# Start of the expert stages: the second gather behind the first, half of the third pair's weights behind the first tile, and fewer dummy products

### What does this kernel compute?

```python
def hierarchical_moe(xn, w_rg, b_rg, w_re, b_re, w_gate, w_up, w_down):
    ...
    for g in range(N_EXPERT_GROUPS):
        h = jax.nn.silu(jnp.einsum('bsd,edf->bsef', xn, w_gate[g])) * jnp.einsum('bsd,edf->bsef', xn, w_up[g])
        y = y + jnp.einsum('bsef,efd->bsd', h * combine[:, :, g, :, None], w_down[g])
    return y
```

### Which lines change?

Three things. GpSimd issues the gather of the second pair's tile only when that of the first has landed. SyncE issues the second half of the third pair's gate and up weights only when TensorE has transposed the first tile, now in layer 1 as well. The dummy products ahead of the first tile are 30 instead of 46 in layer 0 and 26 instead of 34 in layer 1.

```diff
@@ SyncE
                 load_gate_up(l, 2, 0)
-                if l == 0:
-
-                    sp.wait_ge(s_xp, 1)
+                sp.wait_ge(s_xp, pair(l, 0))
                 load_gate_up(l, 2, 1)
@@ GpSimd
                 for i in range(2):
+                    if i:
+
+                        pool.wait_ge(s_xg[0], 16 * buffer_fill(l, 0))
                     gather_rows(xg[i], gather_at[:, i:i + 1]).then_inc(s_xg[i], 16)
@@ TensorE
-                keep_warm(46 if l == 0 else 34, bank(0))
+                keep_warm(30 if l == 0 else 26, bank(0))
                 transpose_pair(0)
```

### Where does the old version spend its time?

How to read it: one execution, slowest core, us unless ns; L and a number is a source line. 1 busy time by engine, 2 the same in 40 slices (tenths; PEclk the granted TensorE clock), 3 DMA queues, 4 the chain that set the end, 5 groups by cost and what they waited for, 6 DMA issues and landing times.

```text
span 876.8 us, 10314 instructions
## 1 busy us (share of the span) xinstructions
PE 786.5 (90%) x3985; PEld 374.6 (43%) x3985; DVE 248.8 (28%) x559; ACT 244.6 (28%) x587; POOL 99.2 (11%) x165
## 2 busy tenths in 40 slices
PE   7999999999999989997887888899899998796975
PEld 6544544455455643332332333397333332232321
DVE  1022328566462351111011111454411111110106
ACT  5321436554344411211111111364012211111101
POOL 2000000000002510111001101040111111101000
PEclk9999999999999999999898999999999998899998
DMA  7997130300002959999999999998599999999985
GB/s 258 236 310 296 44 96 1 97 1 1 1 1 72 421 222 336 416 421 420 421 420 419 419 409 401 362 419 354 236 394 419 419 419 421 422 417 415 407 312 221
DMA packets 75968, 258.09 MB, mean 294 GB/s; under 512 B 28049, under 2 KB 29585, under 8 KB 55952
## 3 DMA queue, kind: packets, MB, share of 16 engines
q1 hardware_dynamic: 66992, 241.16, 70.3%
q0 software_dynamic: 8928, 16.27, 5.0%
HBM read 247.44 MB, written 26.21 MB: 312 GB/s over the span
## 4 chain that ended last, share of the span: by engine, by line
PE 77%; DMA 7%; DVE 6%; issue 5%; ACT 3%; SPq 2%; DVEq 0%; POOLq 0%
PE ps L1919 24%; PE ps L1644 11%; PE ps L1933 10%; PE ps L1796 6%; PE ps L1913 3%; DMA w_pair<-in_w_exp_up_dram 3%; PE ps L1709 3%; PE ps L1609 3%; DMA rest<-in_w_exp_down_dram 2%; PE ps L1852 2%; PE ps L1721 2%; PE ps L1864 2%; PE ps L2052 2%; PE ps L1626 2%; SPq L449 1%
## 5 line engine op out<-in xcount | busy, mean ns | idle before, releaser
L1919 PE MATMUL ps<-w_pair,tmp 128*64 128x512 f32 x704 | 173.2, 648 | 41.4 <-issue 26.5
L1919 PEld LDWEIGHTS ps<-w_pair,tmp 128*64 128x64 f32 x704 | 56.1, 149 | 144.6 <-issue 129.6
L1644 PE MATMUL ps<-w_pair,norm 128*128 128x512 f32 (+1 forms) x256 | 98.7, 545 | 0.4 <-ACT norm L827 0.4
L1112 DVE TENSOR_TENSOR tmp<-tmp,ps 128x256 f32<-128x256 f32 x32 | 13.5, 421 | 293.4 <-ACT tmp L997 293.4
L997 ACT ACTIVATE tmp<-ps 128x256 f32<-128x256 f32 x32 | 12.3, 383 | 270.8 <-PE ps L1919 270.8
L1933 PE MATMUL ps<-w_pair,tmp 128*64 128x512 f32 x336 | 76.7, 598 | 2.1 <-ACT tmp L1000 2.0
L1919 PE MATMUL ps<-norm,tmp 128*64 128x512 f32 x320 | 72.6, 607 | 4.8 <-issue 3.0
L1644 PEld LDWEIGHTS ps<-w_pair,norm 128*128 128x128 f32 x256 | 48.2, 190 | 47.4 <-issue 44.6
L684 POOL DMA_INDIRECT expert_rows<-tmp x30 | 30.0, 1001 | 327.5 <-DVE tmp L1511 327.5
L1796 PE MATMUL ps<-w_pair,norm 128*128 128x512 f32 x128 | 58.0, 593 | 0.0
L992 ACT ACTIVATE tmp<-ps,gains 128x128 f32<-128x128 f32 x128 | 36.5, 368 | 58.8 <-PE ps L1913 58.8
(11 more groups left out here) (243 smaller groups left out, 832.6 us busy)
## 6 DMA issues: line engine op xcount, KB each, us to landing
w_pair<-in_w_exp_gate_dram SPq DMA_DIRECT2D x44, 1024.0 KB, 17.8
w_pair<-in_w_exp_up_dram SPq DMA_DIRECT2D x44, 1024.0 KB, 23.4
w_pair<-in_w_exp_down_dram SPq DMA_DIRECT2D x38, 1024.0 KB, 24.6
rest<-in_w_exp_down_dram SPq DMA_DIRECT2D x22, 1024.0 KB, 23.2
norm<-in_w_exp_gate_dram SPq DMA_DIRECT2D x20, 1024.0 KB
norm<-in_w_exp_up_dram SPq DMA_DIRECT2D x20, 1024.0 KB
w_pair<-in_w_in_dram SPq DMA_DIRECT2D x4, 2048.0 KB, 14.4
norm<-expert_rows SPq DMA_DIRECT2D x16, 512.0 KB, 8.3
```

The costliest lines, as they stand in the source:

```text
L1644: ins = mm(bank(4 + i % 4)[:, 0:n], xT[:, k, b * P:(b + 1) * P], w[:, k, :], start=(k == 0), stop=(k == KD - 1))
L1919: ins = mm(bank(2)[64 * a:64 * a + 64, :], xgT[:, k, 64 * a:64 * a + 64], gu[w][:, a, :, k * FE:(k + 1) * FE], start=(k == 0), stop=(k == ...
```

### How fast was the old version?

| | |
|---|---|
| time, median of 3 runs | 877.62 us (876.82 to 878.22) |
| time of the profiled execution | 878.53 us |
| its span | 876.8 us |
| TensorE busy with products | 786.5 us (90%) |
| VectorE, ScalarE, GpSimd busy | 248.8, 244.6, 99.2 us |
| bytes moved by DMA, mean rate | 258.09 MB, 294 GB/s |
| rate from 621 to 623 us, and from 700 to 780 us | 430 and 420 GB/s |
| all 32 gathers, issue to landing, min/median/max | 4.0/10.1/12.3 us |
| the 3 gathers issued from 604 to 632 us, median | 4.5 us |
| first weight issue of layer 1's fourth pair | at 633.23 us |
| first pair's gate and up products, each layer | 7.09 us |

### What did the forecast say?

The prediction took TensorE to set the pace at the start of both expert stages. Its terms, 3.1 + 1.2 = 4.3 us off 877.6, gave 873.3 us, range 871.9 to 876.0.

### What happened to the run time?

Run time stayed within half a per cent, down by 0.46%.

The changed kernel takes 874.47 us (median of 6 runs, 870.81 to 875.53), the kernel before 877.82 us beside it (6 runs, 876.82 to 879.6). The ratio is 0.9954, 95% interval 0.9936 to 0.9973: 2.4 to 5.6 us off. A ratio of 0.9954 is 4.0 us, somewhat more than the 3.35 us between the medians. The forecast was 873.3 us.

A forecast was written before the change was run, and what follows sets the result against it.

The forecast's parts named there:

- The price of a dummy: Ahead of the first tile's transposes: 46 dummies from 315.09 to 324.83 in layer 0, so about 0.21 us each.
- layer 0: Start of its expert stage: sixteen fewer dummies give 3.4 us, taken as 3.1 because the gather's receipt may come late.
- Layer 1: Start of its expert stage: eight fewer dummies give 1.7 us, taken as 1.2; gather and dummies end near 625.4.
- The second gather: Both layers: it leaves about 4 us later, but is wanted only after the first pair's 7.09 us of products.
- the strongest way to a slower kernel: Second gather lands in 12.3 us against 9.4, losing 2.9 us per layer; layer 1 gains near zero: about 879 us.
- The moved 2 MB: Layer 1: weights costing 5 us at 420 GB/s fall into a hole from 627 to 631, before weights at 633.23.
- The gain is kept: After the stage starts: later weight issues wait for TensorE's products, so transfer-bound stretches (700 to 780) shift and keep the gain.
- two terms: The stage-start gains: 3.1 us in layer 0 and 1.2 us in layer 1, together 4.3 us.

### Why the prediction held, and where it was off

**The main cause.** The gain is the dummy products (products on constants whose results are not used) taken off TensorE's path ahead of the first tile of both expert stages. With only their number reduced, 46 to 30 and 34 to 26, the kernel took 872.89 us against 877.31 us, and with both changes of order added 874.47 against 877.82; with only the two waits added and the old numbers, 878.1 us, a ratio of 1.0008 (0.9995 to 1.002). With 32 more in each layer than before it took 890.14 us. Time follows the number of dummies both ways.

**The price of a dummy, and layer 0.** The prediction took 0.21 us for each and 3.1 us for layer 0, holding 0.3 back for a late receipt. Sixteen fewer made the stretch from the first dummy to the transposes 9.74 - 6.28 = 3.46 us shorter, 0.216 each. The gather, landed 4.4 us after its issue at 315.73, was there at 320.1, ahead of the transposes at 320.45, and held nothing up: the 0.3 us held back were not lost. The Trainium skill, TensorE: Matmul & The Clock Gate, in the section "Wait — 56ns, not 53.3ns?", gives 215.7 ns from one product of 512 columns to the next at the full clock; the trace agrees, with 216 ns.

**Layer 1.** The prediction gave it 1.2 of 1.7 us. It put the first gather's landing at 625.8 on the old trace, by a median of 4.5 us over three gathers, and expected it near the end of 26 dummies, 625.4, once the moved weights were out of its way. The first gather itself had taken 5.2 us, to 626.5, so more stood in the way than the prediction read, and more came off. This term was undersized: the start became 1.72 us shorter. With 2 MB fewer of weights on the queues the gather, issued at 616.56, landed in 3.3 us and not in 5.2, at 619.9 and so ahead of the transposes at 620.57. That the weights were what held it is shown: with the dummies alone reduced, it took 4.9 us, TensorE's weight loads waited 1.07 us for it, and the start gained only 0.88 us; with the weights moved as well and both gathers issued together it took 3.2 us, and the start gained 1.71 us. That these 0.83 us also reach the end is not shown, as the times of these kernels are too close to tell. The Trainium skill, DMA: Bandwidth & Descriptors, section "Queues, rings and completion order", says that each DMA engine takes packets in turn from the queues that have work. That fits a gather slowed beside weights at 428 GB/s, but no run here looked at single packets. Weights beside it do not explain every landing: in layer 0 the first gather took 4.3 to 4.6 us in every kernel, with only 53 and 103 GB/s on the queues behind its issue after the change, and why it took longer there than the 3.3 us of layer 1 stays open.

**The second gather.** It was said to leave later and still be in time, and the strongest way to a slower kernel was that it would take 12.3 us to land against 9.4 us from its issue to its need. (The 879 us given for that case are a slip: 877.6 less 3.1 to 3.4 in layer 0, nothing in layer 1, and twice 2.9 on top make 880.0 to 880.3.) It was issued at 320.91 and 620.61 and took 5.7 and 3.4 us; the second tile's transposes came at 329.95 and 630.07 with no wait for a DMA. So the wait did not come. It did meet the moved weights, which were issued 0.8 us behind it in layer 0 and 1.2 us in layer 1, while it was still on its way. The third gather of layer 1, issued at 622.6, shared the queues with them: it took 8.8 us, against 4.5 before, and was in time too, for the third tile's transposes at 639.48.

**The moved 2 MB.** It was said to fall into a hole before the next weights. They were issued from 621.85, and the next weights at 626.75. At 191 GB/s from 622 to 624 and 434 from 624 to 626, some 1.25 of the 2.1 MB had moved by 626 and about 1.6 by 626.75, so the hole was a little too short for them. It did no harm: the third pair's gate and up products, at 644.59, waited for nothing.

**The gain is kept.** It was argued that later transfers are issued when TensorE's products are done, so that they shift too. The first weights of layer 1's ninth pair were issued at 694.97 us before:

```profile
694.97 0.33 SPq L445 DMA_DIRECT2D norm<-in_w_exp_gate_dram  x1
```

and at 688.48 us after:

```profile
688.48 0.33 SPq L445 DMA_DIRECT2D norm<-in_w_exp_gate_dram  x1
```

That is 6.49 us earlier, and the fourth pair's first weights were 633.23 - 626.75 = 6.48 us earlier; nothing is given back in between. (Of this lead 5.17 us come from the two stage starts and 1.32 us from the stretches ahead of them.) In the transfer-bound stretch behind it the lead was 829.06 - 822.83 = 6.23 us at the last issue of weights, 0.26 us less. The kernel with 32 more dummies in each layer supports it on a larger scale: its stage starts are 13.8 us longer, and 12.8 us arrive by the medians, with an interval of 10.9 to 14.6.

**The size.** The sum said 4.3 us. The stage starts gave 5.17 us, the ratio 4.0 and the medians 3.35, with an interval of 2.4 to 5.6 us that holds them all. So the forecast had two terms that were together 0.87 us too small, and took the whole of the local gain to arrive where 1.2 to 1.8 us of it do not show in the time. The two errors go opposite ways, and the closeness of 873.3 to 874.47 us is partly luck. A loss of 1.2 to 1.8 us is not established either: the same code outside the stage starts differs by as much from profile to profile. Nor is it shown that the two waits cost nothing: without fewer dummies they gave 0.4 us faster to 1.8 us slower. It took 291.7 to 293.7 us between layer 0's first gate product and layer 1's routing products, and 245.8 to 248.2 us from layer 1's first gate product to the end.

**One piece of that spread.** It can be read from the traces. In the last pair the gate and up products come in two halves, and TensorE waits for weights ahead of them. Lines are numbered by each kernel's own file, L1919 before is L1920 after. The timeline before:

```profile
842.86 3.65 PE L1919 MATMUL ps<-w_pair,tmp 128*64 128x512 f32 x16 [2.06 <-DMA w_pair<-in_w_exp_up_dram]
...
848.69 5.30 PE L1919 MATMUL ps<-w_pair,tmp 128*64 128x512 f32 x16 [2.18 <-DMA w_pair<-in_w_exp_up_dram]
```

and after:

```profile
836.69 5.35 PE L1920 MATMUL ps<-w_pair,tmp 128*64 128x512 f32 x16 [2.00 <-DMA w_pair<-in_w_exp_up_dram]
...
842.54 3.65 PE L1920 MATMUL ps<-w_pair,tmp 128*64 128x512 f32 x16 [0.50 <-DMA w_pair<-in_w_exp_up_dram]
```

The same 16 products take 3.65 us or about 5.3. The third number from the end of a stretch is the granted clock; in the slow half it is 0.50 of full speed, which is 1.2 GHz, here before and after:

```profile
850.00:852.00 2.00, 2.00 (x6) 0.47 (x4) 0.00 (x0) 0.00 (x0) 0.00 (x0) 0.50 0.95 306
...
838.00:840.00 2.00, 2.00 (x8) 0.81 (x6) 0.00 (x0) 0.00 (x0) 0.00 (x0) 0.50 0.76 300
```

If the slow half is the first, it eats into the wait for the second half's weights (0.50 us instead of 2.18) and costs nothing: the second half starts 5.85 us behind the first, and 5.83 us without it. If it is the second, about 1.65 us are added to the end. It was the second in the profiles of the kernel before, of the one with only fewer dummies and of the change with both gathers issued together (247.26, 247.10 and 248.15 us from layer 1's first gate product to the end), and it was the first in those of the full change and of more dummies, and neither in that of the two waits with the old dummies (246.05, 245.80 and 245.94 us). TensorE had waited some 2 us ahead of every one of the slow halves, but also 1.5 to 2.5 us ahead of five of the seven fast ones, so that wait alone doesn't decide it. What decides which half it is was not tested, nor whether the change sways it; six profiles of six kernels can't tell.

### What carries over to other kernels?

Filler work ahead of a wait is on the critical path as soon as it outlasts the wait: look whether the first real instruction behind it shows an idle entry, and shorten it until the data's landing and the filler's end meet. When the landing then becomes the limit, look at what is on the DMA queues during those few microseconds, and move what is needed only later behind it; here 2 MB of a third pair's weights made TensorE wait for nothing there. How few filler products would still hold the clock was not tried: 30 and 26 did. And when the expected gain is near the run-to-run spread, read it at the two marks around the edit, and amplify the edit in the other direction to see whether such a shift arrives at the end at all.

### What did the runs show that I had not expected?

- The first gather of layer 1 took 5.2 and 4.9 us beside weights at 428 to 430 GB/s and 3.2 to 3.4 us without them. A second gather issued 1.36 us behind it made no difference (3.2 us with it, 3.3 without).
- A stretch of TensorE at half clock in the last pair costs either about 1.65 us or nothing, by whether it falls in front of a wait for weights or behind the last one.
- Shortening the filler by 3.46 us did not lower the granted clock at the stage start: it stayed 1.00 across the 1.2 us in which TensorE had no products between the transposes and the first gate product.
